# Hybrid attention and state-space layer on eight cores: where two tables and the chunk kernels are made, which up panels are split, and how the gate rows are formed

## The chip, the cores and the metric

One Trainium2 chip, all eight cores. Each core computes 64 of the 512 latent rows of the result. The time is device microseconds of the slowest core, median of the runs shown.

## The reference, cut to what matters

One layer: adaLN, one input projection, two parallel branches, a gated merge, a gated MLP. `x` is 1 x 512 x 1024, the context 256 x 1024, everything float32.

```python
h = modulate(rmsnorm(x, p["norm1_g"]), sh1, sc1)
cq, ckv, kr, u, gl = jnp.split(h @ p["w_in"], IN_SPLITS, axis=-1)
q_l = mla_q(cq, p, cos, sin)                      # 8 heads, 64 + 32 wide
k_l, v_l = mla_kv(ckv, kr, p, cos, sin)
a_l = latent_attention(q_l, k_l, v_l, k_c, v_c) @ p["w_o_attn"]
xs_f, xs_b = s5_states(u, p, xs_cf[:, -1], xs_cb[:, 0])   # 32 groups x 64 complex states, both directions
s_l = ssm_glu(s5_readout(u, xs_f, xs_b, p), p["w_glu"])   # readout = u * d_skip + Re(C xs), both directions
x = x + g1 * merge_branches(a_l, s_l, gl, p["w_out"])
x = x + g2 * conv_ffn(modulate(rmsnorm(x, p["norm2_g"]), sh2, sc2), p)   # up, conv3, silu gate, down
```

## The kernel before, in words

The engines' programs are written out by hand and meet in semaphores, so the order of work on each engine is the order of the code. Weights come as panels of 1 MB (`STREAM`, 84 of them), all issued by SyncE in one order. `positions()` gives each a slot: a ring of six slots, five once `cq` is placed, three from the fifth gate panel on, and for everything from `wo` on (`N_LATE`) slots that also use memory given back by other stages. A load waits until the slot's last panel has been used.

Stages in order: the modulation vectors `mod1` (TensorE) and `mod2` (VectorE, 16 panels), ckv and u products for all 768 tokens, then for the core's own 66 rows cq, uq and eight gate panels; the ukv product for all tokens lies between cq and uq. While TensorE does this, VectorE makes tables for the scan out of powers of the transition: `bp_part(b, i)` and `cp_part(b, i)`, 12 operations for each block `b` of eight groups, in pieces between other work. Blocks 0 and 1 are made early, `bp_part(2)` after the 12 operations of `cp_part(1)` in the loop over the 12 ukv tiles, `cp_part(2)` after `rotation_angles(1)`, right ahead of the copies of the turned queries and keys. Block 3 is POOL's. ScalarE makes sines and cosines of these angles between the last gate panels.

Attention: TensorE turns the keys of one head after the other (L1702), ScalarE copies 512 columns of each, VectorE 256 (L1327); then scores, softmax and values per head.

Scan, four blocks. For block `b`: ScalarE puts u into groups, forward and backward (`group_order`), TensorE turns both (`turn_u(b, 0)`, `turn_u(b, 1)`), ScalarE evacuates (`chunks_of_u`); TensorE turns the BP table (`turn_bp`), ScalarE copies it (`windows`), TensorE multiplies (`products_of_u`, `v_mm`). VectorE rotates the products (four operations on `W`), subtracts and adds, scans twice (L1413), rotates back eight small slices and adds them into the state operands `SBD[0]` and `SBD[1]` (four operations). `outputs(b)` multiplies states with the CP table and the core's own chunks with `TTm`. `TTm` are the chunk kernels: `kernels_of_chunks(b)` leaves forward and backward halves side by side in a bank, `chunk_kernels(b)` on VectorE copies both to `Kf`, adds the overlapping 16 columns and the skip term, and SyncE sends `Kf` to memory and back in another order.

`turn_outputs(b)` and `window_outputs(b)` bring outputs into place, `own_outputs` picks the core's rows, gelu, four `glu` panels, the merge, four `wout` panels. `gate_rows(r)` broadcasts g1 (r = 0) or g2 (r = 1) over rows: POOL makes diagonals `gdiag`, TensorE multiplies ones with them (16 instructions), ScalarE copies.

Up, 22 panels: k-tiles 0 to 3 as plain float32 products, k-tiles 4 to 7 as three float32r products of high and low parts. `up_upper(f)` on ScalarE makes the high part of panel `f`, `up_lower(f)` on VectorE the low part. The first three are made during `wout` (high) and right before the convolution loop (low). A float32 product shows as two instructions in the trace, a float32r product as one.

```python
            for p in range(4):
                pe.wait_ge(h2_ready, p + 2)
                if p >= 2:
                    pe.wait_ge(h2_lo, p - 1)
                own_product("up", 0, h2T, KD, range(2 * p, 2 * p + 2), ROWS + 1)
```

Of the kernel before, what the change touches and what calls it, by code (L numbers as in the profile page):

```python
# [61 lines left out]
N_CQ, N_MID, N_LATE = STREAM.index("cq") + 2, STREAM.index("gate") + 4, STREAM.index("wo")  # L62
# [13 lines left out]
def positions():  # L76
# [47 lines left out]
T_BANK = 6  # L124
X1_BANK = (0, 1, 2, 5)
# [86 lines left out]
def build(nc, a, out):  # L212
    ctx = ExitStack()
    with ctx:
# [37 lines left out]
        dmask = small("dmask", [P, GC])  # L252
# [76 lines left out]
        sqq = [at(f"sqq{i}", 43 + 1.5 * i, [ROWS, QL]) for i in range(2)]  # L329
# [17 lines left out]
        SBD = [at(f"SBD{i}", 150.1875 + 0.625 * i, [P, 2, PB, 2, WIN]) for i in range(2)]  # L347
# [7 lines left out]
        seen = at("seen", 206.5, [NK, 2])  # L355
        yturn = at("yturn", 205.375, [P, L, 32])


        grow = at("grow", 146, [ROWS, D])

        grow2, rest2 = at("grow2", 150, [2 * OWN, D // 2]), at("rest2", 152, [2 * OWN, D // 2])
        gdiag = at("gdiag", 63.25, [P, KD, P])
# [3 lines left out]
        KS = KD // 2  # L366
# [40 lines left out]
        gdiag_ready, grow_mm, grow_ready = sems("gdiag_ready grow_mm grow_ready")  # L407
# [48 lines left out]
        def up_upper(act, f):  # L456
# [3 lines left out]
            if f == 0:  # L460
                act.wait_ge(state_ready, 16)
            elif f == 3:
                act.wait_ge(m_T, 2)
            elif f < 4:
                act.wait_ge(merged_ready, 4)
# [81 lines left out]
        def _(pool):  # L547
# [117 lines left out]
            def gate_diag(r):  # L665

                col = (16, 40)[r]
                sh = [P, KD, P]
                pool.tensor_tensor(gdiag[:, :, :], ident[:, None, :].to_broadcast(sh),
                                   modb[:, col:col + KD, 0, None].to_broadcast(sh), ALU.mult).then_inc(gdiag_ready, 1)  # L670


            pool.wait_ge(t_mm, NB)
            pool.wait_ge(u_T, 4 * NB)
            pool.wait_ge(gain2_ready, 1)
            gate_diag(0)
            pool.wait_ge(grow_mm, 1)
            gate_diag(1)


        @block.scalar
        def _(act):
# [103 lines left out]

            act.wait_ge(rl_ready, 1)
# [26 lines left out]
            for i in range(3):  # L814
                act.wait_ge(u_out[i], 16 * (NT // 3))
# [60 lines left out]

            def decays(b):
# [28 lines left out]
            decays(0)  # L906
            group_order(1)
            for b in range(NB - 1):
# [4 lines left out]
                chunks_of_u(b + 1, 1)  # L913
                if b + 2 < NB:
                    group_order(b + 2)
# [5 lines left out]
            def gate_rows(r):  # L921

                act.wait_ge(grow_mm, r + 1)
                if r == 0:
                    act.activation(grow[:, :], ps[0:ROWS, 3:5, :].rearrange("p a n -> p (a n)"), ACT.Copy).then_inc(grow_ready, 1)
                else:
                    for half in range(2):
                        act.activation(grow2[OWN * half:OWN * half + OWN, :], bank[3 + half][0:OWN, :], ACT.Copy).then_inc(grow_ready, 1)
# [19 lines left out]
            for p in range(4):  # L948
# [4 lines left out]
                if p == 0:  # L953
                    gate_rows(0)
# [5 lines left out]
            for p in range(4):  # L960
# [52 lines left out]
        def _(dve):  # L1013
# [355 lines left out]
            def chunk_kernels(b):  # L1369

                V_.wait_ge(t_mm, b + 1)
                if b:
                    V_.wait_ge(kf_out, 16 * b)
# [636 lines left out]
```

## Time and profile before

| | us |
|---|---|
| median of 3 runs (lowest, highest) | 428.79 (428.1, 429.59) |
| the profiled execution, its own time | 428.65 |
| its span, slowest core (core 2) | 426.8 |
| spans of the eight cores | 421.8 to 426.8 |
| TensorE busy | 368.8 |
| VectorE busy | 296.0 |
| ScalarE busy | 182.5 |
| POOL busy | 57.1 |

Times in rows are from the start of the span. In a timeline a row is one instruction or a run of like ones: start, length, engine, line, operation, tiles; in brackets how long the engine had been idle and who released it. Matmuls overlap, so a row's length can reach into the next. PEclk is the granted TensorE clock as a share of 2.4 GHz.

### The profile page before, as it was taken

How to read it: one execution, taken by the hardware profiler on the slowest of the kernel's cores; microseconds unless marked ns; L12 is line 12 of the kernel's file. 1: busy time of each engine (PE TensorE's matmuls, PEld its weight loads, DVE VectorE, ACT ScalarE, POOL GpSimd, SP SyncE). 2: the span in 40 equal slices, each digit the busy share in tenths (PEclk: the TensorE clock that was granted, in tenths of full speed). 3: DMA queues.
4: the chain of work that ended last, by engine and by line, in shares of the span. 5: the costliest groups of instructions: out<-in, count | busy, mean ns of one | idle time of the engine just before them, and what ended most of it. 6: DMA issues, size and time to landing. Idle time of an engine off the chain costs nothing.

```text
span 426.8 us, 6669 instructions; the slowest of 8 cores (421.8 to 426.8 us)
## 1 busy us (share of the span) xinstructions
PE 368.8 (86%) x2491; PEld 244.3 (57%) x2491; DVE 296.0 (69%) x706; ACT 182.5 (43%) x388; POOL 57.1 (13%) x54
## 2 busy tenths in 40 slices
PE   5048899999999999908986999599897999999995
PEld 1036567654464456606675888353565788888731
DVE  6879399997918999994665869973244666666411
ACT  3566190430115541725566763122241766666410
POOL 1010000000000008999900001010000000000000
PEclk9999679999999999978999999899996999999999
DMA  8999999999855095202200366899999999999200
GB/s 233 308 358 284 344 333 337 321 332 337 250 174 200 1 299 193 99 1 77 72 2 13 76 157 160 270 326 343 337 347 346 341 336 329 328 341 348 94 2 25
DMA packets 22836, 96.81 MB, mean 227 GB/s; under 512 B 3569, under 2 KB 9553, under 8 KB 12820
## 3 DMA queue, kind: packets, MB, share of 16 engines
q1 hardware_dynamic: 21860, 94.68, 68.3%
q10 hardware_dynamic: 944, 1.70, 1.0%
q8 instruction: 20, 0.33, 0.3%
q14 instruction: 12, 0.10, 0.1%
HBM read 94.05 MB, written 2.33 MB: 226 GB/s over the span
## 4 chain that ended last, share of the span: by engine, by line
PE 41%; DVE 12%; ACT 3%; issue 3%; DVEq 0%; ACTq 0%
PE ps L1533 25%; PE ps L1921 5%; DVE CP L1018 3%; PE ps L1711 2%; PE ps L1902 2%; PE ps L1761 2%; PE ps L1702 1%; PE ps L1820 1%; DVE W L1413 1%; DVE btmp L1018 1%; DVE W L1018 1%; PE ps L1847 1%; PE ps L1720 1%; PE ps L1780 1%; PE ps L1806 1%
## 5 line engine op out<-in xcount | busy, mean ns | idle before, releaser
L1026 DVE SCALAR_TENSOR_TENSOR cv<-ps,VEC,cv 128x64 f32<-128x64 f32 x88 | 22.9, 281 | 33.7 <-ACT cv L989 32.1
L1533 PE MATMUL ps<-ring,h2T 128*67 128x256 f32 x176 | 43.3, 391 | 0.3 <-DVE ring_lo L474 0.3
L1533 PE MATMUL ps<-ring,xnT 128*128 128x512 f32 x96 | 41.5, 592 | 0.0
L1144 DVE SCALAR_TENSOR_TENSOR ring<-ring,c_row 128x1024 f32<-128x1024 f32 x32 | 38.6, 1224 | 2.6 <-DMA ring<-in_panels 1.8
L1533 PE MATMUL ps<-ring,hoT 128*66 128x256 f32 (+1 forms) x160 | 33.2, 368 | 0.0
L1533 PE MATMUL ps<-up_hi,h2T_hi 128*67 128x256 f32 x88 | 29.3, 333 | 2.9 <-DVE ring_lo L474 2.9
L1533 PEld LDWEIGHTS ps<-ring,xnT 128*128 128x128 f32 x96 | 18.2, 190 | 22.1 <-issue 22.0
L1533 PEld LDWEIGHTS ps<-ring,h2T 128*67 128x67 f32 x176 | 23.6, 143 | 11.3 <-issue 1.2
L1533 PEld LDWEIGHTS ps<-ring,hoT 128*66 128x66 f32 x160 | 22.1, 138 | 11.4 <-issue 0.9
L1631 PE MATMUL ps<-kvw,xnT 128*128 128x288 f32 x96 | 26.1, 438 | 1.6 <-DVE xnT L1023 1.6
L474 DVE TENSOR_TENSOR ring_lo<-ring,up_hi 128x1024 fp32r<-128x1024 f32 x22 | 26.6, 1218 | 0.0
L980 ACT ACTIVATE Usb<-ps,row_scale 67x256 f32<-67x256 f32 x22 | 10.4, 471 | 37.2 <-PE ps L1533 37.2
L1533 PE MATMUL ps<-ring_lo,h2T_hi 128*67 128x256 f32 x88 | 25.1, 285 | 0.0
L1533 PE MATMUL ps<-up_hi,h2T_lo 128*67 128x256 f32 x88 | 25.1, 285 | 0.0
L1575 PE MATMUL ps<-ring,cs 128*32 128x256 f32 x128 | 11.7, 496 | 15.4 <-DMA ring<-in_panels 14.4
L1631 PEld LDWEIGHTS ps<-kvw,xnT 128*128 128x128 f32 x96 | 19.8, 208 | 7.5 <-issue 1.7
L468 ACT ACTIVATE up_hi<-ring 128x1024 fp32r<-128x1024 f32 x22 | 23.1, 1049 | 0.0
L558 POOL TENSOR_TENSOR qsb<-qsb,qst 66x768 f32<-66x768 f32 x1 | 6.1, 6094 | 119.3 <-DVE qst L1026 119.3
L1533 PE MATMUL ps<-ring,ckv 128*128 128x512 f32 x48 | 21.0, 593 | 0.0
L1921 PE MATMUL ps<-ring,actT 128*64 128x512 f32 x88 | 19.3, 594 | 0.0
L775 ACT ACTIVATE ust<-ps 128x512 f32<-128x512 f32 x6 | 3.6, 597 | 30.0 <-PE ps L1533 30.0
L1702 PE MATMUL ps<-ident,ksb 128*96 128x128 f32 x48 | 7.5, 324 | 10.2 <-DVE kT L1327 10.2
(275 smaller groups left out, 768.9 us busy)
## 6 DMA issues: line engine op xcount, KB each, us to landing
ring<-in_panels SPq DMA_DIRECT2D x78, 1024.0 KB, 17.2
xall<-in_x SPq DMA_DIRECT2D x1, 2048.0 KB, 13.5
TTm<-kf_scratch SPq DMA_DIRECT2D x32, 64.0 KB, 2.4
u_scratch<-ust ACTq DMA_DIRECT2D x6, 256.0 KB, 8.7
ring<-in_panels SPq DMA_DIRECT2D x2, 768.0 KB, 11.0
ustage<-u_scratch SPq DMA_DIRECT2D x8, 192.0 KB, 3.9
ring<-in_panels SPq DMA_DIRECT2D x2, 576.0 KB, 8.3
xall<-in_ctx SPq DMA_DIRECT2D x1, 1024.0 KB, 17.1
```

The costliest lines, as they stand in the source:

```text
L468: act.activation(up_hi[f % 4][:, :], ring[SLOT[n]][:, PW // 2:], ACT.Copy).then_inc(up_hi_ready, 1)
L474: dve.tensor_tensor(ring_lo[SLOT[n]][:, PW // 2:], ring[SLOT[n]][:, PW // 2:], up_hi[f % 4][:, :].bitcast(F32), ALU.subtract).then_inc(up_ ...
L980: act.activation(Usb[f % 3][:, :], own_bank("up", f)[0:ROWS + 1, 0:256], ACT.Identity, scale=row_scale[:, 0:1]).then_inc(up_read, 1)
L1018: return V_.tensor_tensor(o_, x_, y_, op)
L1026: return V_.scalar_tensor_tensor(out=o_, in0=x_, scalar=s, in1=y_, op0=op0, op1=op1)
L1144: ins = V_.scalar_tensor_tensor(out=w[:, i, :] if last else vjunk[:, :], in0=w[:, i, :], scalar=1.0, in1=c_[:, :], op0=ALU.mult, op1=ALU.m ...
L1533: ins = pe.matmul(out_, w_, x_, start=(first and i == 0), stop=(last and i == len(wx) - 1))
L1575: ins = pe.matmul(bank[6 + p % 2][g:g + 32, 0:256], cs[:, k, :], w[:, k, :], start=k < 4, stop=k >= 4)
L1631: ins = pe.matmul(bank[t][:, 0:KVL + ROPE], xnT[:, k, P * t:P * t + P], kvw[:, k, :], start=k == 0, stop=k == KD - 1)
L1702: ins = pe.transpose(bank[2 * (h % 2) + t // 4][0:QK, P * (t % 4):P * (t % 4) + P], ksb[:, t, h, :], ident[:, :])
L1711: ins = pe.matmul(bank[2 * (i % 2) + j][0:ROWS, 0:384], qT[i // 4][:, i % 4, :], kT[i][:, 384 * j:384 * j + 384], start=True, stop=True)
L1921: ins = pe.matmul(bank[4][OWN * half:OWN * half + OWN, :], actT[:, k, :], w[:, kk, 512 * half:512 * half + 512], start=k == 0, stop=k == K ...
```

## The change

- The ring: six slots up to `cq`, the two cq panels in slots 3 and 4, everything from `ukv` to the gates in slots 0 to 2.
- VectorE makes `bp_part(2)` before the statistics of cq, once the last u product is done, and `cp_part(2)` in the second half of the ukv loop. Nothing stands between `rotation_angles(1)` and the query copies.
- ScalarE waits for the writes of staged u before the ukv tiles instead of before the key copies.
- Chunk kernels: TensorE sums both directions in one bank, with one 16-column product more for the skip term (tables `skip`, made at the start); ScalarE copies the result (`kernel_copy`) in place of VectorE's four operations; the kernels come between the two halves of the turned u.
- States: both complex parts in one operation where both directions of sign allow it; `SBD` is one tile.
- Gate rows: TensorE multiplies a broadcast column of `modb` with the identity, both rows at once, ahead of `outputs(3)`; POOL has no part. `wo` panel 0 comes before them, `wo` panel 1 after `outputs(3)`.
- Up panels 0, 1, 2 are plain in all k-tiles (`PLAIN = 3`); high and low parts begin with panel 3.

```diff
+N_CQ, N_LATE = STREAM.index("cq"), STREAM.index("wo")
...
-        slots = [SMALL] if stage == "kr" else [WIDE] if stage == "ckv" else list(range(RING if n < N_CQ else RING - 1 if n < N_MID else RING_MID))
+        slots = [SMALL] if stage == "kr" else [WIDE] if stage == "ckv" else [3, 4] if stage == "cq" else list(range(RING if n < N_CQ else RING_MID))
...
-            if f == 0:
+            if f < PLAIN + 4:
                 act.wait_ge(state_ready, 16)
...
-            dve.wait_ge(up_hi_ready, f + 1)
+            dve.wait_ge(up_hi_ready, f - PLAIN + 1)
...
+            def kernel_copy(b):
+                act.wait_ge(t_mm, b + 1)
+                if b:
+                    act.wait_ge(kf_out, 16 * b)
+                act.activation(Kf[:, :], bank[T_BANK][:, 0:15 * GC], ACT.Copy).then_inc(kf_ready, 1)
...
             diagonal_blocks(0)
             decays(0)
+            kernel_copy(0)
             group_order(1)
...
                 chunks_of_u(b + 1, 1)
+                kernel_copy(b + 1)
...
-                if p < 3:
-                    up_upper(act, p)
-                if p == 3:
-                    act.wait_ge(h2_ready, 4)
-                    act.activation(h2T_hi[:, 0:2, :], h2T[:, 4:6, :], ACT.Copy).then_inc(h2_hi, 1)
             act.wait_ge(h2_ready, 5)
-            act.activation(h2T_hi[:, 2:4, :], h2T[:, 6:8, :], ACT.Copy).then_inc(h2_hi, 1)
-            gate_rows(1)
+            act.activation(h2T_hi[:, :, :], h2T[:, KS:, :], ACT.Copy).then_inc(h2_hi, 1)
...
+            V_.wait_ge(kv_done, LAT_TILES + U_TILES)
+            for i in range(12):
+                bp_part(2, i)
...
-                    cp_part(1, i) if i < 12 else bp_part(2, i - 12)
+                    cp_part(1 + i // 12, i % 12)
...
-            for i in range(12):
-                ch.wait()
-                cp_part(2, i)
...
+                    w_, c_, s_ = W[:, :, d, :, at_], ec[:, d, :, at_], es[:, d, :, at_]
+                    ta, tb = (v[:, d, :, 0:2 * WIN].rearrange("p m (r k) -> p r m k", r=2) for v in (tmpA, tmpB))
+                    ch(tt(ta, w_, c_[:, None].to_broadcast([P, 2, PB, WIN]), ALU.mult))
+                    ch(tt(tb[:, 0], w_[:, 1], s_, ALU.mult))
+                    ch(stt_(tb[:, 1], w_[:, 0], -1.0, s_, ALU.mult, ALU.mult))
...
+                for m in range(PB):
+                    rows = slice(32 * m, 32 * m + 32)
+                    for r in range(2):
+                        pe.matmul(out_[rows, 0:P], bbd[:, r, 1, m, :], CP_[b][:, r, 1, m, GC:GC + P], start=r == 0, stop=False)
+                    pe.matmul(out_[rows, P:15 * GC], bbd[:, 0, 0, m, :], CP_[b][:, 0, 0, m, GC:P], start=False, stop=False)
+                    pe.matmul(out_[rows, P - GC:P], bbd[:, 0, 0, m, :], CP_[b][:, 0, 0, m, 0:GC], start=False, stop=False)
+                    pe.matmul(out_[rows, P - GC:15 * GC], bbd[:, 1, 0, m, :], CP_[b][:, 1, 0, m, 0:P], start=False, stop=False)
+                ins = pe.matmul(out_[:, P - GC:P], ident[:, :], skip[:, b, :], start=False, stop=True)
...
                     turn_u(b + 1, 0)
+                    kernels_of_chunks(b + 1)
                     turn_u(b + 1, 1)
-                    kernels_of_chunks(b + 1)
...
-            for p in range(2):
-                own_product("wo", p, oT, 4)
-            outputs(NB - 1)
-            pe.wait_ge(v_read, 2 * NB)
-            gate_rows(0)
+            own_product("wo", 0, oT, 4)
+            pe.wait_ge(v_read, 2 * NB)
+            for col, banks in ((16, (3, 4)), (40, GROW2_BANK)):
...
+            outputs(NB - 1)
+            own_product("wo", 1, oT, 4)
```

ScalarE from the first diagonal blocks to the windows of block 1 (`U`, `Ub` are evacuations of turned u, `utok` the reordering, `Win` the windows), before:

```order
L873 ACTIVATE bbd<-BB 64x16x16 x2
L887 ACTIVATE decay_212<-r_94 128x8
L889 ACTIVATE decay_212<-r_94 128x4x95 x2
L849 ACTIVATE utok<-ustage,seen 96x1024
L849 ACTIVATE utok_b_201<-ustage,seen 96x512
L849 ACTIVATE utok_b_202<-ustage,seen 96x512
L873 ACTIVATE bbd<-BB 64x16x16 x2
L839 ACTIVATE U_206<-ps 128x384 x2
L839 ACTIVATE Ub<-ps 128x384 x2
L849 ACTIVATE utok<-ustage,seen 96x1024
```

and with the change:

```order
L855 ACTIVATE bbd<-BB 64x16x16 x2
L875 ACTIVATE decay_210<-r_94 128x8
L877 ACTIVATE decay_210<-r_94 128x4x95 x2
L863 ACTIVATE Kf<-ps 128x240
L831 ACTIVATE utok<-ustage,seen 96x1024
L831 ACTIVATE utok_b_200<-ustage,seen 96x512
L831 ACTIVATE utok_b_201<-ustage,seen 96x512
L855 ACTIVATE bbd<-BB 64x16x16 x2
L821 ACTIVATE U_205<-ps 128x384 x2
L821 ACTIVATE Ub<-ps 128x384 x2
L863 ACTIVATE Kf<-ps 128x240
L831 ACTIVATE utok<-ustage,seen 96x1024
```

A copy of the chunk kernels now stands ahead of each reordering.

TensorE at the end of the scan, with the change (`oT` are the wo panels, `modb` the gate rows, `SBD` and `TTm` outputs 3, `yT` the first GLU panel):

```order
L1494 MATMUL ps<-ring_57,oT 66x512 x4
L1814 MATMUL ps<-ident,modb 66x128 x16
L1723 MATMUL ps<-CP_165,SBD 10x128 x16
L1727 MATMUL ps<-TTm_208,U_204 10x128 x4
L1723 MATMUL ps<-CP_165,SBD 10x128 x16
L1727 MATMUL ps<-TTm_208,U_204 10x128 x4
L1494 MATMUL ps<-ring_58,oT 66x512 x4
L1494 MATMUL ps<-ring_59,yT 66x512 x4
```

Before, both wo panels came ahead of outputs 3 and one row of gates behind them.

## Rows read from the trace of the kernel before

**Rows 1.** Chain of waits, core 2: start us, us, what.
```profile
174.89 0.94 DVE CP L1018
...
192.36 6.00 PE ps L1702 x36
...
240.08 2.79 PE ps L1820 x64
```

**Rows 2.** Timeline of VectorE, core 2, around the statistics of cq.
```profile
128.60 0.15 DVE L1018 TENSOR_TENSOR own_st<-own_st 66x1 f32<-66x1 f32 x1 [9.81 <-ACT cq_junk L782]
...
142.38 0.68 DVE L1018 TENSOR_TENSOR BP<-BB,LP 128x512 f32<-128x512 f32 x1
```

**Rows 3.** Timeline of TensorE, core 2, own rows' panels and first key transposes.
```profile
122.65 5.36 PE L1533 MATMUL ps<-ring,hoT 128*66 128x192 f32 x32
...
152.56 27.79 PE L1533 MATMUL ps<-ring,hoT 128*66 128x256 f32 x128
...
180.65 1.48 PE L1702 MATMUL ps<-ident,ksb 128*96 128x128 f32 x12
```

**Rows 4.** Timeline of ScalarE, core 2: its first two key copies.
```profile
182.93 1.07 ACT L818 ACTIVATE kT<-ps 96x512 f32<-96x512 f32 x2
```

**Rows 5.** Loads of the ring's panels, core 2, 145 to 186: issues and landings.
```profile
L495 SPq DMA_DIRECT2D ring<-in_panels x6: 328/328/328, 148.9 to 170.0; - x6
...
DMA to landing us min/median/max: 4.9/6.7/8.8
```

**Rows 6.** Timeline of TensorE, core 2, in the blocks.
```profile
229.98 2.43 PE L1533 MATMUL ps<-CP,bbd 128*32 128x128 f32 x32 [1.31 <-ACT bbd L873]
...
244.41 0.85 PE L1806 MATMUL ps<-order,utok_b 96*128 96x96 f32 x8 [0.72 <-ACT U L839]
```

**Rows 7.** Timeline of ScalarE, core 2, in the blocks.
```profile
230.79 1.14 ACT L849 ACTIVATE utok<-ustage,seen 96x1024 f32<-96x1024 f32 x1
...
238.81 2.06 ACT L897 ACTIVATE Win<-ps 128x512 f32<-128x512 f32 x4
```

**Rows 8.** Timeline of VectorE, core 2, in the blocks.
```profile
243.02 0.96 DVE L1018 TENSOR_TENSOR W<-ps,E 128x768 f32<-128x768 f32 x1 [1.50 <-PE ps L1820]
...
249.87 0.45 DVE L1367 STREAM_TRANSPOSE yturn<-ps 128x256 f32<-128x256 f32 x1 [3.30 <-PE ps L1765]
250.24 0.25 DVE L1375 COPY Kf<-ps 128x128 f32<-128x128 f32 x1
...
281.17 1.04 DVE L1018 TENSOR_TENSOR SBD<-tmpA,tmpB 64x80 f32<-64x80 f32 x4
```

**Rows 9.** Timeline of TensorE, core 2: both wo panels.
```profile
275.04 7.08 PE L1533 MATMUL ps<-ring,oT 128*66 128x512 f32 x16 [0.55 <-DVE yturn L1367]
```

**Rows 10.** Timeline of core 2 at the first up panels.
```profile
317.43 0.42 ACT L963 ACTIVATE junk<-x 66x256 f32<-66x256 f32 x1 [2.12 <-DVE x L1018]
...
318.31 1.89 PE L1533 MATMUL ps<-ring,h2T 128*67 128x256 f32 x8
...
338.46 1.91 PE L1533 MATMUL ps<-ring,h2T 128*67 128x256 f32 x8 [0.31 <-DVE ring_lo L474]
```

**Rows 11.** Chain of waits, core 2, second gate row and up panels.
```profile
316.61 1.75 PE ps L1847 x16
...
323.10 7.58 PE ps L1533 x32
...
345.72 3.15 PE ps L1533 x20
348.86 0.40 PE ps L1902 x4
```

**Rows 12.** Chain of waits of core 3 (second gate row), then of core 0 (up).
```profile
317.45 1.75 PE ps L1847 x16
...
322.64 4.75 PE ps L1533 x32
```

**Rows 13.** Window of core 2: us, busy of each engine, PEclk, DMA share, GB/s.
```profile
324.00:326.00 2.00, 2.00 (x10) 1.93 (x10) 1.22 (x2) 0.07 (x1) 0.00 (x0) 0.50 1.01 356
```

More of the change, by code:

```diff
@@ L124 @@
 T_BANK = 6
+GROW2_BANK = (2, 5)
 X1_BANK = (0, 1, 2, 5)
@@ L328, in build @@
         qsb = at("qsb", 151, [ROWS, H, QK])
-        sqq = [at(f"sqq{i}", 43 + 1.5 * i, [ROWS, QL]) for i in range(2)]
+        sqq = [at(f"sqq{i}", 145 + 1.5 * i, [ROWS, QL]) for i in range(2)]
         tq = at("tq", 46, [ROWS, 4, H, ROPE // 2])
@@ L346, in build @@
         TTm = [at(f"TTm{i}", kb, [P, GB, P]) for i, kb in enumerate((138, 189.375))]
-        SBD = [at(f"SBD{i}", 150.1875 + 0.625 * i, [P, 2, PB, 2, WIN]) for i in range(2)]
+        SBD = at("SBD", 150.1875, [P, 2, 2, PB, 2, WIN])
         decay_ = [at(f"decay{i}", kb, [P, 2, PB, NK]) for i, kb in enumerate((76.25, 12))]
@@ L663, in _ @@
             bp_table(3)
[L665 to L678, printed above, removed]
         @block.scalar
@@ L784, in _ @@
                 act.activation(cqs[:, 192 * p:192 * p + 192], own_bank("cq", p)[0:ROWS, 0:192], ACT.Copy).then_inc(cq_read, 1)
+            for i in range(3):
+                act.wait_ge(u_out[i], 16 * (NT // 3))
             act.wait_ge(rl_ready, 1)
@@ L919, in _ @@
             window_outputs(NB - 2)
[L921 to L928, printed above, removed]
+            act.wait_ge(u_T, 4 * NB)
+            act.wait_ge(grow_mm, 1)
+            act.activation(grow[:, :], ps[0:ROWS, 3:5, :].rearrange("p a n -> p (a n)"), ACT.Copy).then_inc(grow_ready, 1)
             def own_gelu(part, blocks):
@@ L953, in _ @@
                 if p == 0:
-                    gate_rows(0)
+                    act.wait_ge(y_mm, NB)
+                    act.wait_ge(own_done, rank("wo", 0) + 1)
+                    for half in range(2):
+                        act.activation(grow2[OWN * half:OWN * half + OWN, :], bank[GROW2_BANK[half]][0:OWN, :], ACT.Copy).then_inc(grow_ready, 1)
                 if p == 3:
@@ L1040, in _ @@
             V_.wait_ge(consts_ready, 1)
-            ch.step(V_.tensor_reduce(dmask[:, :], ident[:, :].rearrange("p (g c) -> p c g", c=GC), AX.X, ALU.add))
+            ch.step(V_.tensor_reduce(skip[:, 0], ident[:, :].rearrange("p (g c) -> p c g", c=GC), AX.X, ALU.add))
             V_.tensor_reduce(msel[:, :], ident[:, :].rearrange("p (g c) -> p c g", c=32)[:, 0:2, :], AX.X, ALU.add).then_inc(msel_ready, 1)
             V_.wait_ge(vec_in, 16)
+            for b in range(NB - 1, -1, -1):
+                ch.step(ts(skip[:, b], skip[:, 0], VEC[:, V_DSKIP + b:V_DSKIP + b + 1]))
             dm = lambda v: v.rearrange("p (d m) -> p d m", d=2)
@@ L1508, in conv_product @@
                 tt(actT[:, f, :], cv[f % 2][:, 0, :], sl[f % 2][:, :], ALU.mult).then_inc(act_ready, 1)
-            for f in range(3):
-                up_lower(V_, f)
+            V_.wait_ge(h2_hi, 1)
+            V_.wait_ge(h2_ready, 5)
+            tt(h2T_lo[:, :, :], h2T[:, KS:, :], h2T_hi[:, :, :].bitcast(F32), ALU.subtract).then_inc(h2_lo, 1)
             for f in range(KF + 1):
@@ L1791, in kernels_of_chunks @@
                     pe.wait_ge(kf_ready, b)
+                out_ = bank[T_BANK]
                 for m in range(PB):
-                    for d in range(2):
-                        c0 = GC * d
-                        ins = product(bank[T_BANK][32 * m:32 * m + 32, P * d:P * d + P],
-                                      [(bbd[:, r, d, m, :], CP_[b][:, r, d, m, c0:c0 + P]) for r in range(2)])
+                    rows = slice(32 * m, 32 * m + 32)
[5 more added lines that the diff above has]
+                ins = pe.matmul(out_[:, P - GC:P], ident[:, :], skip[:, b, :], start=False, stop=True)
                 ins.then_inc(t_mm, 1)
@@ L1841, in _ @@
                     products_of_u(b + 1)
-            def gate_rows(r):
-                pe.wait_ge(gdiag_ready, r + 1)
+            pe.wait_ge(kf_ready, NB)
+            own_product("wo", 0, oT, 4)
+            pe.wait_ge(v_read, 2 * NB)
+            for col, banks in ((16, (3, 4)), (40, GROW2_BANK)):
                 for k in range(KD):
-                    ins = pe.matmul(bank[3 + k // 4][0:ROWS, P * (k % 4):P * (k % 4) + P], ones[:, 0:ROWS], gdiag[:, k, :], start=True, stop=True)
-                ins.then_inc(grow_mm, 1)
+                    ins = pe.matmul(bank[banks[k // 4]][0:ROWS, P * (k % 4):P * (k % 4) + P],
+                                    modb[:, col + k, 0:1].to_broadcast([P, ROWS]), ident[:, :], start=True, stop=True)
+            ins.then_inc(grow_mm, 1)
+            outputs(NB - 1)
             pe.wait_ge(y_turned, NB - 1)
-            for p in range(2):
-                own_product("wo", p, oT, 4)
-            outputs(NB - 1)
-            pe.wait_ge(v_read, 2 * NB)
-            gate_rows(0)
+            own_product("wo", 1, oT, 4)
             def turn_merged(j):
```

74 lines of the change are left out of this document (21 added, 53 removed).

## The prediction

> **What bounds the kernel now.** I read the chain of waits of the slowest core (core 2) first, then the timeline of each engine wherever that chain leaves TensorE, the chains of two other cores at the same places, and the granted clock last. The profiled execution took 428.65 us, its slowest core 426.8. Nearly all of the chain is TensorE. It leaves TensorE at four places, and the change touches all four.
>
> First, ahead of the key transposes: from 174.89 VectorE makes the CP table of block 2, and TensorE goes on only at 192.36, when VectorE has at last copied a key [rows 1]. Second, the four blocks of the scan: VectorE waits 1.50 for TensorE's products before block 1 and 3.30 for the outputs of block 0 inside it [rows 8]; from there it is VectorE's own work that counts. Third, from the last state to the first GLU panel. Fourth, the first up panels: TensorE stands still after half of panel 0 until VectorE has made low parts of weights (318.31 and its 1.89, then 323.10), runs at the lower clock after that, and waits again before 338.46 [rows 10, 11, 13].
>
> **The change, term by term** (times of core 2).
>
> *Two tables, key copies.* The CP table leaves the place ahead of the key copies. The BP table of block 2 moves into VectorE's 9.81 us of waiting before 128.60, but can start only when the last u product is done, at 122.65 [rows 2, 3]. Twelve operations of 0.68 end at 130.9: what follows is 2.3 late. In the loop over the ukv tiles six pairs become CP operations, 576 columns instead of 512, 0.07 longer each: 0 to 0.8 more. I take 2.7 in all. Everything that VectorE releases up to the angles moves by it, the query chain on POOL and ScalarE's sines and cosines too. So ScalarE, not VectorE, now opens the way: its first key copy goes from 182.93 to 185.6 [rows 4], and TensorE resumes one copy (0.5) later, at 186.2, instead of 192.36: -6.1. The 36 transposes took 6.00, twelve others at full clock 1.48 [rows 1, 3], so 36 need 4.4 there. TensorE's idle stretch shrinks from 10 to 3 us, so that the clock may fall later or not at all: 0 to 1.7 less, I take 0.9. Term: **-7.0** (-6.1 to -7.8).
>
> The gate panels pay for it. With cq in slots 3 and 4 they use three slots, and the first is requested only when the ukv product is done, at 148.9. Alone, a panel lands in 4.9 us [rows 5], at 153.8; TensorE wants it at 152.56 [rows 3]. The gates end 1.2 later, at 181.5, under ScalarE's 185.6, and so does the query chain: nothing. The skip tables at the start run where VectorE waits for ScalarE's row sums, ScalarE's wait for the staged u where it waits for the first ukv product, and POOL's diagonals were beside VectorE's work: nothing.
>
> *Blocks.* VectorE loses the chunk kernels, 0.83 each (250.24 to the next product at 251.07), two in block 0, one each in blocks 1 and 2. Its four additions (1.04) become two of twice the width; a column costs 1.2 ns (0.96 for 768), so 0.70, and eight products become six: 0.5 less per block [rows 8]. Were it the bound from block 1 on, that would be 2 x 0.83 + 3 x 0.5 = 3.2. But the copy goes to ScalarE, behind a wait for the chunk kernels and ahead of the reordering for the next block. The kernels are 42 instructions instead of 32, over the same columns plus 16: 2.4 if columns count [rows 6], 3.15 if instructions do; I take 2.9. The copy of 240 columns costs 0.4, under the 0.51 of a window copy of 512 [rows 7]. In block 0 the reordering starts at 229.98 + 2.9 + 0.4 = 233.3 instead of 230.79 and takes 2.3 (1.14 for 1024 columns, and two halves of 512). TensorE turns the first half of u (0.8), and now makes the kernels of block 1 before the second half: 235.6 + 0.8 + 2.9 + 0.8 = 240.1. ScalarE evacuates (0.5), copies (0.4), reorders (2.3) and only then copies a window (0.5), so the products of 2.79 [rows 1] end at 246.6 instead of 242.9. The outputs of block 0 follow 6.9 later before (249.8); now without the wait of 0.72 in between [rows 6], and with 0.5 more of kernels: 253.3. VectorE is **3.4 late** there. It gains 0.83 + 0.5 in block 1, the same less 0.5 of waiting for outputs 1 in block 2, and 0.5 in block 3. Term: **+0.7** (kernels at 2.4: -0.8; at 3.15 with a copy of 0.5: +2.2).
>
> Here a page can be weighed. The row gives 0.075 us per instruction at 128 columns [rows 6], and none at 16. The Trainium skill (TensorE: Matmul & The Clock Gate, Back-to-back issue gap) has starts never closer than some 25 ns however few the columns. By it, as an estimate, ten more instructions are 0.25 and the kernels 2.65; the blocks would come out at -0.3, and the time at 417.8.
>
> *Last state to GLU.* Both rows of gates (1.75 each, [rows 11]) and wo panel 0 (half of 7.08, [rows 9]) go where TensorE waits for VectorE's block 3. Outputs 2 ended before 275.04 and end near 275.7; with 3.5 + 3.5 that is 282.7, and the last state comes at 282.9 (it was 282.2, [rows 8]). It fits, barely. After outputs 3 a wo panel (3.5) stands where a row of gates stood. Term: **+1.7** (1.5 to 2.6, if the gates run over).
>
> *Up.* The row of gates before the last turn of x1 goes, but x1 itself is ready only at 317.4: panel 0 starts at 317.7 instead of 318.31 [rows 10]. Panels 0 to 2 are plain, 3.47 each (27.79 for eight gate panels of this shape, [rows 3]), with two turns of 0.4 [rows 11]; then panel 3 with a turn, 3.5. VectorE and ScalarE have those ten us for one low part that took them two. Panel 4 starts at 332.4 instead of 338.46. That each plain panel costs 0.3 more than a split one (3.15, [rows 11]) is in this count. The period after it stays. Term: **-6.1** (-5.3 to -6.3).
>
> *Other cores.* Core 2 lost more to the clock here than core 0 (7.58 against 4.75 for 32 products), while core 3 reached the second row of gates 0.84 later than core 2 [rows 11, 12]. Without the stall the later core is the slowest: **+0.8** (0 to 0.9).
>
> Sum: -7.0 + 0.7 + 1.7 - 6.1 + 0.8 = -9.9, from 428.65 to 418.75; the median of the runs shown is 0.14 above the profiled one: **418.9 us**. A measurement of this kernel tells about 0.3% (1.3 us) from no change.
>
> **Rivals.**
> - *Three slots starve the gates.* If landing takes 8.8 as for the slowest of these panels [rows 5], a panel comes every (8.8 + 3.47) / 3 = 4.1; the gates end near 186, and with the last cosine behind them the first key copy is at 187.8: +2.2, **421.1**. For it: all eight now queue one behind another. Against: nothing else is on the queues. Chance 0.12.
> - *The clock falls inside the blocks.* TensorE now waits 2.7 twice on the way into block 1. After a wait of 3 us at the up panels it ran at 1.2 GHz [rows 13], which cost core 2 2.8 more than core 0. One or two falls: +2.8 to +5.6, **423.1**. The Trainium skill (TensorE: Matmul & The Clock Gate, What's actually happening) calls throttled the default that activity releases; the rows agree. Chance 0.12.
> - *Slower than before: it falls in every block.* ScalarE's wait for the kernels recurs in blocks 1 and 2. If TensorE then runs each of three blocks mostly at half clock, some 4.5 us each, that is +13.5: **432.4**. It decides once TensorE, not VectorE, is the bound in all three. Against: behind block 1 the reordering is off the chain. Chance 0.04.
> - *The blocks keep all of VectorE's saving* (kernels and copy hidden): -3.2 instead of +0.7, **415.0**. Against: ScalarE's order of work, above. Chance 0.08.
> - *No change:* the stream of panels sets the end, and all that is won is waited for at the down panels. Against: no wait for a down panel is on the chain. **428.8**, chance 0.02.
>
> **Numbers.** The forecast has 0.62. Its own bounds sum to -13.4 and -5.7, seldom all on one side; the range reaches to the rivals next to it: **414.8 to 423.5**. Faster by over 0.3% come the forecast, starved gates, a fall or two, and the kept saving: 0.94. Within 0.3%: 0.02. Slower: 0.04.
>
> **What would show it.** Scores 6 to 8 us sooner, with ScalarE's key copy as the releaser; VectorE waiting 5 us or more before block 1, and the last state within 2 us of its place once the first term is allowed for; a wo panel between outputs 3 and GLU; up panels 0 to 3 without a wait and at the 2.4 GHz level. Wrong would be: scores under 5 us sooner (gates or angles later than thought); blocks shorter by over 2 us (kernels or copy cheaper) or longer by over 3 (the clock); a wait for a low part at panel 3 or 4.

## The result, and the profile after

| | before | changed |
|---|---|---|
| median of four runs, us | 428.45 | 425.26 |
| profiled execution, its span, us | 428.65, 426.8 | 425.32, 423.4 |
| slowest core of it | 2 | 5 |
| spans of the eight cores, us | 421.8 to 426.8 | 416.8 to 423.4 |

The ratio is 0.9922, with 0.9893 to 0.995 as its 95% interval: 3.2 us less, where 9.9 were forecast. The new time, 425.3, lies outside the range of 414.8 to 423.5.

First the spans, since the slowest core is now another one.

```profile
core 2: 420.2 us, clock 0.976
...
core 5: 423.4 us, clock 0.970
```

Core 2, on which the prediction was worked out, won 6.6 us; the slowest span fell by 3.4. In the other two executions near 425 us the slowest cores were 3 (423.2) and 4 (423.3), each time with the lowest mean clock of the eight, 0.970 as here. The chain of waits of core 2 ahead of the scores (start us, us, what):

```profile
148.22 6.04 DMA ring<-in_panels
...
154.40 20.92 PE ps L1494 x96
...
184.88 0.49 ACT kT L800
185.37 0.04 issue
185.41 4.41 PE ps L1664 x36
...
190.41 1.49 PE ps L1673 x4
```

The key copies are as forecast: ScalarE's copy opens them, TensorE resumes at 185.41 instead of 192.36 and turns 36 tiles in 4.41 instead of 6.00 [rows 1]. The scores of core 2 start at 190.41, and at 198.95 before: 8.5 sooner. The same chain of core 5:

```profile
148.89 6.75 DMA ring<-in_panels
...
187.75 0.49 ACT kT L800
...
193.28 1.49 PE ps L1673 x4
```

Here the first gate panel is requested 0.7 later and takes 0.7 longer, so it lands 1.4 later. Timeline of TensorE on core 5, and windows of it (us, length, PE busy, PEclk, DMA share, GB/s):

```profile
155.78 4.48 PE L1494 MATMUL ps<-ring,hoT 128*66 128x256 f32 x13 [3.05 <-DMA ring<-in_panels]
```

```profile
154.00:156.00 2.00, 0.22 (x1) 0.85 1.01 340
156.00:158.00 2.00, 2.00 (x6) 0.50 1.01 422
```

After a wait of 3.05 the clock is at its lower level, and the 96 instructions of the chain take 22.41 instead of the 20.92 of core 2, whose window from 154 to 160 reads 1.00 after a wait of 2.34. From the end of the uq panel (the last products ahead of the gates) to the first score, core 5 takes 40.55. The seven others take 38.3 to 38.6, although TensorE waits there for the gate panel between 1.07 and 2.40: up to 2.4 us that wait costs the scores nothing, since VectorE's angles are done only then (on core 2 at 176.93, and ScalarE uses them from 177.03).

Now the blocks. TensorE on core 2 from the products of block 0 to those of block 1, with only the rows around its waits:

```profile
218.88 0.86 PE L1786 MATMUL ps<-Ub,Win 128*64 128x96 f32 x16
...
224.10 0.39 PE L1761 MATMUL ps<-CP,bbd 128*32 128x128 f32 x2
224.42 0.40 PE L1762 MATMUL ps<-skip,ident 128*128 128x16 f32 x2
227.53 0.88 PE L1772 MATMUL ps<-order,utok 96*128 96x96 f32 x8 [2.72 <-ACT utok_b L831]
...
237.89 0.88 PE L1786 MATMUL ps<-U,Win 128*64 128x96 f32 x16 [2.11 <-ACT Win L885]
...
240.56 1.56 PE L1786 MATMUL ps<-Ub,Win 128*64 128x96 f32 x16
```

The last group of 16 products takes 1.56 where the one of block 0 took 0.86, with the same tiles. The windows say why:

```profile
226.00:228.00 2.00, 0.47 (x6) 1.00 0.21 64
228.00:230.00 2.00, 2.00 (x20) 0.73 0.64 106
230.00:232.00 2.00, 2.00 (x20) 0.50 0.72 157
232.00:234.00 2.00, 2.00 (x23) 0.91 0.04 9
...
236.00:238.00 2.00, 0.11 (x3) 1.00 0.21 54
238.00:240.00 2.00, 2.00 (x42) 0.79 0.73 123
240.00:242.00 2.00, 2.00 (x27) 0.50 0.51 72
```

The windows of the two waits (226 and 236) read 1.00; the clock falls to its lower level, 1.2 GHz, once TensorE works again: twice in 12 us. ScalarE, core 2, shows what TensorE waits for: the copy of the kernels, behind a wait, and the reordering behind the copy.

```profile
224.85 0.37 ACT L863 ACTIVATE Kf<-ps 128x240 f32<-128x240 f32 x1 [2.50 <-PE ps L1762]
225.12 1.14 ACT L831 ACTIVATE utok<-ustage,seen 96x1024 f32<-96x1024 f32 x1
...
233.74 0.88 ACT L821 ACTIVATE Ub<-ps 128x384 f32<-128x384 f32 x2 [4.62 <-PE ps L1772]
234.49 0.38 ACT L863 ACTIVATE Kf<-ps 128x240 f32<-128x240 f32 x1
...
237.18 2.02 ACT L885 ACTIVATE Win<-ps 128x512 f32<-128x512 f32 x4
```

VectorE, core 2:

```profile
242.25 0.96 DVE L1000 TENSOR_TENSOR W<-ps,E 128x768 f32<-128x768 f32 x1 [11.90 <-PE ps L1786]
...
249.57 0.45 DVE L1351 STREAM_TRANSPOSE yturn<-ps 128x256 f32<-128x256 f32 x1 [3.77 <-PE ps L1727]
...
261.40 0.45 DVE L1351 STREAM_TRANSPOSE yturn<-ps 128x256 f32<-128x256 f32 x1 [1.00 <-PE ps L1727]
...
278.72 0.67 DVE L1000 TENSOR_TENSOR SBD<-tmpA,tmpB 64x160 f32<-64x160 f32 x2
```

It waits 11.90 ahead of block 1 (1.50 before, [rows 8]), 3.77 for outputs 0 and 1.00 for outputs 1. Two stretches will measure all that follows, since they are nearly alike on all cores: from the end of products 0 to the end of products 1 (here 219.74 to 242.12, 22.4), and from there on to the end of the last state (279.39, so 59.7 from products 0):

| us after the end of products 0 | products 1 | last state |
|---|---|---|
| before, eight cores | 14.6 | 53.9 to 54.4 |
| changed, eight cores | 22.4 to 22.7 | 59.7 to 60.4 |

So the blocks cost some 6 us on every core, and not 0.7. The tail came as forecast: TensorE, core 2,

```profile
276.13 3.66 PE L1814 MATMUL ps<-ident,modb 128*66 128x128 f32 x32
279.71 1.06 PE L1723 MATMUL ps<-CP,SBD 128*10 128x128 f32 x32
...
282.02 3.65 PE L1494 MATMUL ps<-ring,oT 128*66 128x512 f32 x8
285.50 4.88 PE L1494 MATMUL ps<-ring,yT 128*66 128x512 f32 x11
```

A wo panel stands between outputs 3 and GLU: 6.1 from state to GLU instead of 4.2. On core 2 the gate rows end 0.3 after the last state (279.39), so that outputs 3 begin at 279.71; on the seven other cores they fit ahead of it, and the stretch is 5.84. And the up panels of core 2, panels 0 and 1 in one row of the chain, then panel 4 in the timeline:

```profile
316.93 6.91 PE ps L1494 x32
323.83 0.40 PE ps L1864 x4
```

```profile
331.93 1.91 PE L1494 MATMUL ps<-ring,h2T 128*67 128x256 f32 x8 [0.30 <-DVE ring_lo L471]
```

No wait and no low clock up to panel 3; panel 4 follows at 331.93 after a wait of 0.30, as the same panel had 0.31 before [rows 10]. From the first up row to the end it takes 103.4 to 103.5 on every core; before it was 108.5 on core 2 and 105.6 on core 0.

One of the four executions of the changed kernel took 440.5 us, with cores 0 and 1 at a mean clock of 0.915, and on the three chips of the experiments most cores had such a mean, with 0.81 for some 160 us ahead of the scores, so that totals are 16 to 17 us higher there (before: 444.4 to 445.0) and only kernels on one chip are compared in total, while the stages behind the scores ran at the two usual levels.

### The profile page after: what moved, and what is told of

Its sections match the earlier page's. It is cut to its first block, busy times and chain, and to the rows that moved or that the text cites. A ratio compares the mean times of both kernels' runs of the same rounds, so it can differ in the third digit from the quotient of the medians.

```text
span 423.4 us, 6703 instructions; the slowest of 8 cores (416.8 to 423.4 us)
## 1 busy us (share of the span) xinstructions
PE 372.1 (88%) x2519; PEld 246.5 (58%) x2519; DVE 281.7 (67%) x674; ACT 180.5 (43%) x388; POOL 48.3 (11%) x52
## 4 chain that ended last, share of the span: by engine, by line
PE 74%; SPq 8%; ACT 5%; DMA 5%; DVE 4%; issue 2%; DVEq 0%; ACTq 0%
PE ps L1494 46%; PE ps L1593 6%; SPq L492 6%; DMA ring<-in_panels 5%; PE ps L1881 5%; PE ps L1786 2%; PE ps L1673 2%; PE ps L1723 2%; PE ps L1864 2%; PE ps L1758 2%; PE ps L1772 1%; PE ps L1664 1%; SPq L490 1%; DVE W L1000 1%; DVE W L1379 1%
## 5 line engine op out<-in xcount | busy, mean ns | idle before, releaser
L1494 PE MATMUL ps<-ring,h2T 128*67 128x256 f32 x200 | 46.7, 379 | 0.3 <-DVE ring_lo L471 0.3
L1494 PE MATMUL ps<-ring,hoT 128*66 128x256 f32 (+1 forms) x160 | 34.7, 380 | 3.0 <-DMA ring<-in_panels 3.0
L1494 PEld LDWEIGHTS ps<-ring,h2T 128*67 128x67 f32 x200 | 26.2, 139 | 12.6 <-ACT Usb L962 0.4
L1494 PEld LDWEIGHTS ps<-ring,hoT 128*66 128x66 f32 x160 | 22.7, 143 | 15.5 <-issue 5.6
L1494 PEld LDWEIGHTS ps<-ring,xnT 128*128 128x128 f32 x96 | 18.2, 190 | 22.1 <-issue 22.0
L1537 PE MATMUL ps<-ring,cs 128*32 128x256 f32 x128 | 10.3, 447 | 16.8 <-DMA ring<-in_panels 16.0
L1494 PE MATMUL ps<-up_hi,h2T_hi 128*67 128x256 f32 x76 | 24.9, 327 | 0.0
L471 DVE TENSOR_TENSOR ring_lo<-ring,up_hi 128x1024 fp32r<-128x1024 f32 x19 | 23.2, 1219 | 0.0
L1494 PE MATMUL ps<-ring_lo,h2T_hi 128*67 128x256 f32 x76 | 21.2, 279 | 0.0
L1494 PE MATMUL ps<-up_hi,h2T_lo 128*67 128x256 f32 x76 | 21.2, 279 | 0.0
L465 ACT ACTIVATE up_hi<-ring 128x1024 fp32r<-128x1024 f32 x19 | 20.0, 1050 | 0.0
L1000 DVE TENSOR_TENSOR W<-ps,E 128x768 f32<-128x768 f32 x8 | 7.6, 952 | 16.7 <-PE ps L1786 16.6
```

Of the source, the lines that this page charges most:

```text
L471: dve.tensor_tensor(ring_lo[SLOT[n]][:, PW // 2:], ring[SLOT[n]][:, PW // 2:], up_hi[f % 4][:, :].bitcast(F32), ALU.subtract).then_inc(up_ ...
L1000: return V_.tensor_tensor(o_, x_, y_, op)
L1494: ins = pe.matmul(out_, w_, x_, start=(first and i == 0), stop=(last and i == len(wx) - 1))
L1537: ins = pe.matmul(bank[6 + p % 2][g:g + 32, 0:256], cs[:, k, :], w[:, k, :], start=k < 4, stop=k >= 4)
```

## The experiments

Theory: the order loses the time. The kernels between the halves of u, and ScalarE's copy ahead of its reordering, make two waits, and a fall of the clock follows each. All stretches below are counted from the end of products 0; in the first traces the first score lies 29.3 ahead of it. Rival 1: the summed kernels are simply longer. Rival 2: another part (merged states, ring) loses it.

**e1_kernels_last: both orders restored, kernels still summed in PSUM.**

```diff
                     turn_u(b + 1, 0)
-                    kernels_of_chunks(b + 1)
                     turn_u(b + 1, 1)
+                    kernels_of_chunks(b + 1)
...
-            kernel_copy(0)
             group_order(1)
+            kernel_copy(0)
...
-                kernel_copy(b + 1)
                 if b + 2 < NB:
                     group_order(b + 2)
+                kernel_copy(b + 1)
```

> The changed kernel with the chunk kernels behind both halves of the turned u, and ScalarE's copy of them behind its reordering for the next block; the sum in PSUM, the merged states and all else stay. Measured in the changed kernel on every core: from the first score product to the end of the products of block 1 51.7 to 52.0 us (43.9 before), to the last state 89.0 to 89.7 (83.3 before). Theory (order and clock: the two orders leave TensorE idle for 2.7 and 2.1 us on the way into block 1, and it then runs at the lower clock for 3.4 us each time): no wait above 1.5 us and no low clock there, products of block 1 done 45 us after the first score, last state 83 us after it, 419 us in all. Rival (the summed kernels are simply 0.9 us longer each, and the copy 0.4 on ScalarE): products of block 1 still 49 to 50 us after the first score, last state 87 to 88, 423.5 to 424.5 us.

Measured: products 1 at 16.0 on three cores without a low clock and 17.6 on the others, last state at 54.8, 54.8 and 55.3 on the three and 56.4 to 57.1 on the others. Total 445.5, before 445.0 beside it (ratio 1.0026, 0.9994 to 1.0058: no difference shown). Theory and rival are both right in part: 3.0 to 5.3 us come back, but no core reaches the 53.7 (83 less 29.3) of the theory, and on five cores the clock fell all the same, although no wait of TensorE is longer than 1.5.

**e2_old_kernels, e2_again: old chunk kernels in their old places**, with VectorE's four operations; all other parts stay changed.

> The changed kernel with the chunk kernels as they were: both directions side by side in the bank, four operations of VectorE, in their old places; tables, ring, merged states, gate rows and plain panels stay as changed. Theory (order and clock): products of block 1 done 43.9 us after the first score as before, last state 81.8 (83.3 less three merged blocks of 0.5), 417.5 to 418.5 us in all; against the kernel with both orders restored at most 1.5 us better, so that the sum in PSUM itself is worth little either way. Rival (the longer kernels are the cost): this one alone gets back the blocks' 6 us, and is 5 us faster than the one with the orders restored. A third (something outside the chunk kernels, as the merged states or the place of the reading of staged u, costs the time): last state still 86 or more after the first score, 422 us or more.

Measured: products 1 at 14.6 on six cores (16.1 and 16.2 on two with a low clock), last state at 52.1 to 52.6 on them. Total 443.0, before 445.0 (ratio 0.9976, 0.9935 to 1.0017: no difference shown). Rival 2 is out: with the merged states the last state comes 1.9 us sooner than before (52.08 against 53.9 to 54.0), where 1.5 had been expected. Rival 1 as put is out too (e1 is 2.5 us behind, not 5), but 2.8 us of the last state (54.84 against 52.08) belong to the summed kernels even in the good order.

**e4_reorder_first: ScalarE's order alone** (the last two pieces of the diff of e1: the copy behind the reordering, in both places).

> The changed kernel with only ScalarE's order changed: the reordering of u for the next block ahead of the copy of the chunk kernels, while TensorE keeps the kernels between the halves of u. Theory (order and clock): the first wait (2.7 us) goes and the first fall with it (1.7 us), the second wait (2.1 us, for the windows behind the reordering) and its fall stay: products of block 1 done 47.5 us after the first score, last state 85 us after it, 421 us. Rival (only the wait counts, the clock falls all the same): 49.2 and 86.7 us, 422.7 us. Rival (the kernels' length is the cost): under 1 us gained.

Measured: six cores at 18.7 to 18.8 and 55.9 to 56.5, two without a low clock ahead of products 1 at 17.1 and 54.6; 47.5 and 85 were 18.2 and 55.7 after products 0. The first wait shrinks from 2.72 to 0.5, the second stays at 2.11. Total 444.9, before 445.0. The place of one copy in ScalarE's order is worth about 4 us of the 6.

**e3_filler, f2_filler_fit: products that keep TensorE busy in its waits.**

```diff
             kernels_of_chunks(0)
+            filler(16)
...
                     turn_bp(b + 1)
+                    if b == 0:
+                        pe.wait_ge(u_evac, 8)
+                        filler(12)
                     products_of_u(b + 1)
```

> The changed kernel with products of the identity with itself into a free bank where TensorE now waits: 16 of them (some 2.4 us) ahead of the turn of u for block 1, 12 (some 1.8 us) ahead of the products of block 1; they add nothing to the result. Theory (TensorE's low clock there comes from its own two idle stretches): the granted clock stays at the upper level through block 1; products of block 1 done 48.5 us after the first score instead of 51.9 (1.7 us less for each of two falls), last state about 3 us sooner, 422 us. Rival (the clock falls for another reason, or VectorE is the bound behind it anyway): products of block 1 as late as now or later, 425 to 426 us.

Measured: no low clock on any core in block 1; products 1 at 20.65, last state 57.7 on six cores: 2.0 sooner at products 1, where 3.4 had been expected. Total 447.2, before 445.0. The filler was too long: 0.22 us each, not the 0.15 taken from the chunk kernels' rows. So it was fitted, 12 and 8:

> The changed kernel with filler products that fit into TensorE's two waits: 12 instead of 16 ahead of the turn of u for block 1, 8 instead of 12 ahead of its products (in the first form they took 0.22 us each and ended 0.8 and 0.6 too late). Theory: no low clock in block 1 and no delay, so that the two falls show their full price: products of block 1 19.3 us after those of block 0 (22.65 in the change, 20.65 with the long filler), last state 56.5 to 57 (60.1 and 57.7). Rival (part of what the long filler won was not the clock): 20.5 and 57.7 again.

Measured: 19.43 on all eight cores, last state at 56.45 on four (56.7 to 57.7 on the rest). Core 0, TensorE:

```profile
253.65 2.92 PE L1798 MATMUL ps<-ident 128*128 128x128 f32 x24
256.52 0.88 PE L1772 MATMUL ps<-order,utok 96*128 96x96 f32 x8
...
265.30 0.88 PE L1786 MATMUL ps<-U,Win 128*64 128x96 f32 x16 [0.33 <-ACT Win L885]
265.98 0.86 PE L1786 MATMUL ps<-Ub,Win 128*64 128x96 f32 x16
```

```profile
254.00:258.00 4.00, 4.00 (x40) 1.00 0.27 68
258.00:262.00 4.00, 4.00 (x53) 1.00 0.48 100
```

Total 446.5, before 444.4. Nothing but useless work was added. TensorE goes on behind the first wait 7.79 after products 0 (at 248.73 here), as it does in the change, and products 1 come 3.2 us sooner: that is the price of the two falls, 1.6 each.

**s1_kernels_alone: the kernel before, with the chunk kernels' part alone** (sum in PSUM, `skip`, `kernel_copy`, between the halves of u).

> The kernel before with this one part of the change: chunk kernels summed in one bank (42 instructions instead of 32), between the halves of the turned u, and copied by ScalarE ahead of its reordering. Nothing else is changed. Theory (this part alone loses the blocks' time, by the waits, the clock and its length): from the end of the products of block 0 to the end of those of block 1 22.6 us instead of 14.6, to the last state 60 to 61 instead of 54.0, and 6 us slower than before in all. Rival (it takes the other parts too, as the merged states or the ring, to lose it): 57 or less, and 3 us slower or less.

Measured: products 1 at 22.65 on four cores, 21.04 on three, 19.43 on one, as they had two, one or no low clock; last state 61.0 to 61.2 on the four. Total 449.6, before 444.4: ratio 1.0122 (1.0092 to 1.0151). The part alone makes the kernel slower by 5.2 us.

These cores differ in their clock alone, for TensorE waits 2.72 and 2.11 on all eight. The same holds for runs of the changed blocks below: in g1 five of eight cores had one fall, and in p2 core 2 had none. TensorE there, its two waits and a window over both (us, length, PE busy, PEclk, DMA share, GB/s):

```profile
253.72 0.88 PE L1774 MATMUL ps<-order,utok 96*128 96x96 f32 x8 [2.72 <-ACT utok_b L831]
262.50 0.88 PE L1788 MATMUL ps<-U,Win 128*64 128x96 f32 x16 [2.12 <-ACT Win L885]
250.00:268.00 18.00, 13.17 (x183) 1.00 0.43 101
```

Its products 1 come at 19.43, as in f2, without any filler. So a wait of this length can bring a fall and need not; what decides between the two is left open.

**k1_no_skip_product: e1 without the skip product.**

> The kernel with chunk kernels behind both halves of u and copied late, and with the last product of each chunk kernel (the skip term by the identity, 128 rows by 16 columns) left out: that term is missing from the result. Without a clock fall that kernel took 16.0 us from products 0 to products 1 and 54.8 to the last state. Theory (TensorE is the bound, and of the 0.94 us by which a kernel grew 0.6 are this product: 0.2 of waiting for the four row groups to end, 0.4 for itself): 14.8 and 52.4. Rival (the growth is in the 16-column pieces of each group): at least 15.8 and 54.3.

Measured, in one execution: 15.47 (16.02 with it) on seven cores, and 12.3 per further block instead of 12.7; last state 53.38 to 54.05 on them. A miss for both, between theory and rival: the product costs 0.44 to 0.55, not 0.6, once per block and not twice ahead of products 1. It is half of the growth of 0.94.

**a0_change_again, g1_gate_slot, b1_both: the gate panel.** g1 gives the first gate panel slot 3; b1 is e2 with that.

```diff
-[3, 4] if stage == "cq" else
+[3, 4] if stage == "cq" else [3] if stage == "gate" and len(n_of[stage]) == 1 else
```

> The changed kernel itself, as the measure for the three kernels run beside it. If TensorE's two waits and their two clock falls in block 1 are the loss, every core shows again 60.1 us from the end of the products of block 0 to the last state (54.0 before). First gate panel used between 149.5 and 156 us, the cores' scores 6 to 7 us apart. 3.2 us faster than before, if the chip gives the clocks of the first measurement.

> The changed kernel with the first gate panel in slot 3, free since the first cq panel, so that it is requested some 25 us sooner; the other seven stay in slots 0 to 2. Theory (the first gate panel, asked for only when the ukv product is done, lands 4.9 to 6.8 us later, and the core on which it lands last is the slowest): TensorE begins the gates without a wait on every core, ends them by 181.5 on the latest instead of 185.1, and the slowest core is 3.5 us faster, the median core 1 to 1.5. Rival (the angles of ScalarE and VectorE open the key copies, as the prediction had it): gates sooner, first scores not, under 0.5 us gained.

> The changed kernel with the old chunk kernels in their old places, beside the changed kernel on one chip. In the first run of it the stretch from the end of the products of block 0 to the last state took 52.1 us on cores without a clock fall and 53.6 to 54.5 on three with one, against 60.1 in the changed kernel. So 7 to 8 us less than the changed kernel. Rival (the slowest core's time follows the gate panel and the clock ahead of the scores, and the blocks' saving is waited away at the up panels): 3 us or less.

> Both at once: old chunk kernels in their old places, and the first gate panel in slot 3. Theory (the two losses are separate and add up): 10.5 to 11.5 us less than the changed kernel, 14 less than before. Rival (with the gates sooner VectorE's angles become the bound ahead of the key copies): no better than the old chunk kernels alone by more than 1.5 us.

| | median us (before: 444.53) | ratio to before |
|---|---|---|
| a0_change_again | 449.06 | 1.0075 (1.0038 to 1.0113) |
| g1_gate_slot | 447.68 | 1.0060 (1.0028 to 1.0092) |
| e2_again | 443.25 | 0.9980 (0.9943 to 1.0016) |
| b1_both | 439.72 | 0.9873 (0.9812 to 0.9934) |

a0: last state at 59.8 to 60.8, as forecast; but by the medians the change is 4.5 us slower than before here (1.7 to 5.0 by the interval). e2_again is 5.8 below it, short of 7 to 8. g1 is 1.4 below, not 3.5, and the two intervals overlap, so that a gain is not shown; b1 is 9.3 below, short of 10.5. That this is more than the two parts added (7.2) is within the intervals. Two cores of g1 had the clock of the first measurement; there the early gate panel won nothing. Core 3, ScalarE and then TensorE:

```profile
178.40 1.49 ACT L722 ACTIVATE E<-E 128x1536 f32<-128x1536 f32 x1 [2.40 <-DVE E L1008]
```

```profile
153.34 27.84 PE L1494 MATMUL ps<-ring,hoT 128*66 128x256 f32 x128
...
186.79 5.57 PE L1664 MATMUL ps<-ident,ksb 128*96 128x128 f32 x25 [3.83 <-ACT kT L800]
```

The gates start without a wait, ScalarE then waits 2.40 for VectorE's angles, TensorE 3.83 for ScalarE, and the transposes run at the lower clock (6.89 in the chain for 36, against 4.41). From the end of the uq panel to the first key copy core 3 takes 32.7, as core 2 of the change does; to the scores it takes 40.8, where the change took 38.3 to 38.6. The rival held on these cores, and more than held: gates sooner, scores 2.4 later, by the clock behind a longer wait.

**p2_two_plain: panel 2 split again** (`PLAIN = 2`, its high and low part right behind those of h2).

> The changed kernel with up panels 0 and 1 plain and panel 2 in high and low parts again, made right behind those of h2. In the changed kernel from the start of panel 0 to the end took 103.4 us on every core without a wait there. Theory (two plain panels, 7.3 us with their turn, already hide the first low part): 103.1, as a split panel is 0.3 shorter. Rival (the low part of panel 2 and all behind it come late, as before the change): a wait at panel 2 or 3, the clock falls behind it, 104.5 to 106.

Measured, in one execution: 103.1 to 103.3 from the first up row to the end (103.4 to 103.5 with three). Two plain panels do; the third costs 0.3 on seven cores and 0.1 on core 2. Total 448.3, before 444.4.

## Why the prediction was wrong, point by point

- **Key copies, -7.0.** Right in kind, 1.5 too small on core 2 (8.5; 6.0 on core 5, 7.3 to 10.8 on the others). Of the 8.5, 0.7 lie ahead of these stages: the uq products end at 152.06, and ended at 152.72 before. TensorE's resuming gave 6.3, close to the 6.1, and the transposes 1.6 instead of 0.9, as they ran wholly at the upper level.
- **Blocks, +0.7: this step failed.** Measured from the first score to the last state: +5.7 on core 2, +5.8 to +6.4 on the others. Step by step to products 1, on cores without a fall there: 14.6 before; plus 1.4 for the summed kernels and their copy (e1, 16.0); plus 1.1 for the kernels between the halves of u (e4, 17.1); plus 2.3 for ScalarE's copy ahead of its reordering (f2, 19.4); plus 3.2 for two falls of the clock makes the 22.65 of the change, 8.1 late. From there to the last state it takes 37.3 to 37.7 instead of 39.3 to 39.9, and some 2.0 come back: the merged states alone give 1.5 to 1.9 (e2, from 37.5), the kernels taken from VectorE alone 0.8 to 1.2 (s1, 38.1 to 38.6). The text had products 1 at 246.6 instead of 242.9, 3.7 late; without the clock they are 4.8 late (f2), since two kernels are each 0.5 longer than it took. The rest is the rival "the clock falls inside the blocks", which was given 0.12: it came true on all eight cores. Its price of 2.8 a fall, taken from the up panels, was too high: 1.6 was measured. That its 423.1 lies near the result is its mechanism; the closeness of the number is in part luck. The text said that TensorE waits 2.7 twice there, had seen what a wait of 3 did at the up panels, and still costed the forecast at full clock. The Trainium skill (TensorE: Matmul & The Clock Gate, What's actually happening) calls throttled the default and full clock what activity earns; the trace agrees, with 0.50 in the windows behind both waits. The same waits pass without a fall on some cores of other runs, so its cost was not certain beforehand; but the chance of 0.12 was too small.
- **Kernels, 2.9.** They took 3.4, to the end of the row at 224.42, where [rows 6] has 2.43. By the issue gap of the Trainium skill (TensorE: Matmul & The Clock Gate, Back-to-back issue gap) it would have been 2.65, as an estimate; the measurement decides, and it lies above both. k1 prices the last product at 0.44 to 0.55: after products for single groups of 32 partitions comes one over all 128. The Trainium skill (TensorEngine Tiling (Array Packing), Key Properties) has a change of tiling mode drain the engine, which fits the 0.32 from the start of the last group's row (224.10) to 224.42; no run here separates a drain from the product itself. Two side sums of the text are off, and the forecast uses neither: by its own steps, with three kernels and two copies in the way, kernels of 2.65 would give -0.05 and not -0.3, and 3.15 with a copy of 0.5 would give +1.7 and not +2.2.
- **VectorE's saving behind block 1.** Of the 3.0 us from products 1 to the last state (3.7 late there, 0.7 here) 2.1 came on core 2: blocks 2 and 3 now follow TensorE's 11.83 per block on nearly all cores (11.65 and 11.71 before), and VectorE waits for outputs.
- **Last state to GLU, +1.7; up, -6.1.** Right: +1.95 and -5.7 on core 2 (from GLU to the first up row 0.7 less, from there to the end 5.05 less).
- **Slowest core, +0.8.** Measured +3.2. The first panel's time to landing differs by core (6.04 and 6.75 here), and with 3.05 us of wait core 5 also met a fall of the clock at the gates. Core 0 ended its uq panel at 152.74, as core 5 did at 152.73, waited 2.40 without a fall, and has its scores 2.1 sooner. "The gates end under ScalarE's 185.6: nothing" was true for seven cores, for cores 0 and 2 by a hair, and false for core 5. The rival of starved gates was right in its place, and had the wrong means: it is the first panel's landing and the clock behind the wait, not the pace of three slots (the gates of core 2 ran 27.8 from end to end, as before).

On core 2 that is -8.5 + 5.7 + 1.95 - 5.7 = -6.6; core 5 is 3.2 above it; the slowest span fell by 3.4.

## What to carry to other kernels

Each wait that a change adds to TensorE is to be priced twice, by its length and by the low clock that may follow it; here waits of 2.7 and 2.1 us cost up to 3.2 us more than themselves, and dummy products in the waits got that back. When work moves to another engine to relieve one, look at what stands behind it in that engine's order: a copy of 0.4 us in ScalarE's program held back a reordering that the next block needed. And work out a gain for the latest core, not for the slowest of one trace: a panel that landed 1.4 us later, with a fall of the clock behind the wait, made another core the slowest.

## What the runs showed of the hardware

With the clock at 0.81 the change is slower than the kernel before, with the same program. Windows of core 2, a0:

```profile
100.00:104.00 4.00, 4.00 (x9) 0.81 1.01 384
220.00:224.00 4.00, 4.00 (x27) 0.85 0.00 0
224.00:228.00 4.00, 4.00 (x43) 1.00 0.00 0
```

TensorE's gates take so long then that VectorE's table is hidden behind them even in its old place. VectorE on core 0 of s1, where the table stands as before (the kernel before itself has no trace at this clock): it is done at 200.2 and waits for TensorE.

```profile
199.45 0.76 DVE L1026 TENSOR_TENSOR CP<-CP,btmp 128x576 f32<-128x576 f32 x1
204.07 0.77 DVE L1334 COPY qT<-ps 96x264 f32<-96x264 f32 x2 [3.87 <-PE ps L1683]
```

From the end of the gates to the scores s1 and a0 both take 7.93, where the first trace of before has 18.2 to 19.6: the first term, the largest gain, is gone. What is left is 6.1 in the blocks and 1.7 in the tail, less 0.7 and 2.1 ahead of and in the up panels (core 0: 105.5 to 103.4): +5.0, and a0 measured +4.5. The Trainium skill (TensorE: Matmul & The Clock Gate, Seeing it yourself) has a current limiter that takes a whole die to 13/16; here the 0.81 agrees, but in g1 cores 2 and 3 had 0.978 and 0.970 while cores 0 and 1 of that die had 0.914 and 0.909, so it went by pairs of cores in that run, as in the execution of 440.5 us (cores 0 and 1 at 0.915, cores 2 and 3 at 0.974 and 0.982). Nor did it come back under load in a0: from 340 to 360 TensorE of core 2 is busy for 19.70 of 20 us, at a clock of 1.00.

In one program a fall of the clock cost the same each time: products 1 of s1 came at 19.43, 21.04 or 22.65, in steps of 1.61. Whether one came was not settled by the length of the wait. Behind the waits of 2.72 and 2.11 us cores of s1 had both falls, the first alone, the second alone or none; with no wait above 1.5 us (e1) five of eight cores had one, with none above 1.31 us (e2) two of eight, and in the first trace of before no core had one there.
